# Order of the weight loads around the first input projection of a two-block model on one core

## What was changed

In the stage ahead of the projection, the load of the first later modulation tile gives way to the load of the second tile of `w_in`. In the projection, the loads go on with the third tile, and both modulation tiles are loaded behind the sixth. VectorE makes both sums at the head of its last pass, behind the norms of the fifth tile, in place of before and behind the splits of the second tile.

```diff
             sp.wait_ge(env.w_used, 2)
-            pieces.load_tile(sp, d["ada_w"], LATER[0] * W, W, by_dve=True)
+            pieces.load_tile(sp, d["w_in"], W)
...
-            for j in range(1, len(cols)):
+            for j in range(2, len(cols)):
                 pieces.load_tile(sp, d["w_in"], j * W, cols[j])
-                if j == 1:
-                    pieces.load_tile(sp, d["ada_w"], LATER[1] * W, W, by_dve=True)
+            for n in range(2):
+                pieces.load_tile(sp, d["ada_w"], LATER[n] * W, W, by_dve=True)
...
-            modulate(env, pieces, dve, step, mod, c_act, 0)
             for m in range(2):
                 pieces.split(dve)
-            modulate(env, pieces, dve, step, mod, c_act, 1)
             for j in range(len(cols)):
+                if j == len(cols) - 1:
+                    modulate(env, pieces, dve, step, mod, c_act, 0)
+                    modulate(env, pieces, dve, step, mod, c_act, 1)
                 at = 0
```

## What the kernel has to compute

```python
cond = jax.nn.silu(c)
mod = (cond @ ada_w[l] + ada_b[l])[:, None, :]
sh1, sc1, g1, sh2, sc2, g2 = jnp.split(mod, 6, axis=-1)
h = rms_norm(x, ln1_g[l]) * (1.0 + sc1) + sh1
...
z = h @ w_in
q_n, kc, vc, ks, vs, kw, vw, g_n, q_m, k_m, v_m = jnp.split(z, points, axis=-1)
qn = rms_norm(_heads(q_n, NSA_HEADS), nsa_q_gain)
```

## Where the time went without the edit

| | |
|---|---|
| median of 3 runs | 3974.54 us |
| the profiled execution | 3971.95 us |
| its span | 3970.2 us |
| mean granted clock of TensorE | 0.927 |
| TensorE busy | 3416.6 us (86%) |
| VectorE busy | 2934.1 us (74%) |
| ScalarE busy | 1404.5 us (35%) |
| rounding of the tiles on this ring, 128x2048 and smaller | 105.0 us in 56, idle before 175.8 us |
| splitting of the same tiles | 125.8 us in 56, idle before 114.4 us |

### Profiler output for the unedited kernel

How to read it: one execution, slowest core, us unless ns; L and a number is a source line. 1 busy time by engine, 2 the same in 40 slices (tenths; PEclk the granted TensorE clock), 3 DMA queues, 4 the chain that set the end, 5 groups by cost and what they waited for, 6 DMA issues and landing times. The chain is left out here.

```text
span 3970.2 us, 41502 instructions
## 1 busy us (share of the span) xinstructions
PE 3416.6 (86%) x14118; PEld 2387.4 (60%) x14118; DVE 2934.1 (74%) x4737; ACT 1404.5 (35%) x1698; POOL 766.5 (19%) x798
## 2 busy tenths in 40 slices
PE   6978893899999999999289998978888988888876
PEld 4766672678877887787278777754443434344432
DVE  4554455799999999998498436448888888888885
ACT  2223321677777777776213344211111111111110
POOL 0000102110000000000100010014444444444442
PEclk8967895899999999999699989989999999999999
DMA  5350013799999999997422401259999999999997
GB/s 213 97 208 0 0 48 120 273 374 372 375 379 374 371 380 377 372 371 289 150 84 86 130 29 43 85 223 420 421 420 410 412 421 407 421 418 404 422 420 324
DMA packets 254228, 1106.00 MB, mean 279 GB/s; under 512 B 21985, under 2 KB 31329, under 8 KB 188225
## 3 DMA queue, kind: packets, MB, share of 16 engines
q1 hardware_dynamic: 166242, 521.50, 36.1%
q0 software_dynamic: 81152, 562.08, 34.4%
q10 hardware_dynamic: 6720, 20.97, 1.3%
HBM read 1071.43 MB, written 33.06 MB: 278 GB/s over the span
## 5 line engine op out<-in xcount | busy, mean ns | idle before, releaser
L2230 PE MATMUL peer_acc<-peer_rows,peer_diag 128*128 128x512 f32 x2048 | 980.9, 627 | 219.4 <-DVE peer_diag L2382 219.1
L1554 DVE TENSOR_TENSOR moe_w_lo<-ring,moe_w_hi 128x2048 fp32r<-128x2048 f32 x384 | 861.6, 2286 | 49.2 <-ACT moe_w_hi L1470 49.1
L2230 PEld LDWEIGHTS peer_acc<-peer_rows,peer_diag 128*128 128x128 f32 x2048 | 389.9, 199 | 747.9 <-issue 413.1
L1470 ACT ACTIVATE moe_w_hi<-ring 128x2048 fp32r<-128x2048 f32 x384 | 716.1, 1922 | 148.1 <-DMA ring<-in_exp_w 66.1
L2165 POOL DMA_INDIRECT peer_rows<-in_peer_uv,peer_ids x512 | 575.6, 1124 | 916.1 <-PE peer_acc L2230 682.9
L2377 DVE CUSTOM_DVE_ANT_0 peer_rows<-peer_rows,peer_h 128x1024 f32<-128x1024 f32 x512 | 618.4, 1223 | 155.5 <-DMA peer_rows<-in_peer_uv,peer_ids 146.4
L2289 ACT ACTIVATE peer_gelu<-peer_dot 128x2 f32<-128x2 f32 x256 | 52.0, 203 | 1128.5 <-DVE peer_dot L2377 1128.5
L1333 POOL COPY moe_col<-slots 128x1 uint32 (+1 forms) x32 | 55.2, 1725 | 966.3 <-PE moe_tp L1362 962.4
L2382 DVE TENSOR_SCALAR peer_diag<-consts_sb,peer_gelu,peer_gates 128x128 f32<-128x128 f32 x512 | 162.1, 394 | 68.4 <-ACT peer_gelu L2289 67.3
L241 DVE TENSOR_TENSOR mix_lo<-ring,mix_hi 128x2048 fp32r<-128x2048 f32 (+1 forms) x56 | 125.8, 2259 | 114.4 <-ACT mix_hi L232 113.9
L1379 PE MATMUL moe_yp<-moe_w_hi,moe_hidt_hi 128*128 128x512 f32 x512 | 167.4, 408 | 2.3 <-DVE moe_hidt_lo L1549 2.2
(11 more groups left out here) (486 smaller groups left out, 6011.3 us busy)
## 6 DMA issues: line engine op xcount, KB each, us to landing
ring<-in_exp_w SPq DMA_DIRECT2D x384, 1024.0 KB, 7.3
ring<-in_w_in SPq DMA_DIRECT2D x38, 1024.0 KB, 5.2
ring<-in_ada_w SPq DMA_DIRECT2D x16, 1024.0 KB, 7.8
y_rows<-moe_y ACTq DMA_DIRECT2D x32, 512.0 KB, 6.9
ring<-in_ada_w SPq DMA_DIRECT2D x4, 2048.0 KB, 17.9
ring<-in_w_out SPq DMA_DIRECT2D x8, 1024.0 KB, 5.0
ring<-in_peer_wq SPq DMA_DIRECT2D x4, 2048.0 KB, 19.4
peer_rows<-in_peer_uv,peer_ids POOLq DMA_INDIRECT x512, 12.5
```

The lines of the kernel that those rows point to most:

```text
L1470: nc.scalar.activation(w_hi[:, slot, :], env.ring[:, slot, :], ACT.Copy).then_inc(hi_done, 1)
L1554: nc.vector.tensor_tensor(w_lo[:, slot, :], env.ring[:, slot, :], w_hi[:, slot, :].bitcast(F32), ALU.subtract).then_inc(lo_done, 1)
L2230: last = nc.tensor.matmul(acc[:, t % 2, q, :], diag[:, n % SL], rows[:, n % SL, D + q * W:D + (q + 1) * W], start=first, stop=final)
```

## Measured

About level: a run takes 0.32% less time than it did.

The changed kernel took 3963.04 us, median of 7 runs (3955.49 to 3967.11), against 3975.27 us for the kernel before (7 runs, 3972.22 to 3976.99). The ratio is 0.9968, with a 95% interval of 0.9957 to 0.9980: about 12 us faster, with 8 to 17 us inside the interval. The forecast was 3968 us in a range of 3964 to 3973 us.

A forecast was written before the change was run, and what follows sets the result against it. TensorE was taken as the projection's bound: about 20 us gained, most given back to the sums, leaving 7 us, less perhaps 1 us for a slow TensorE start. Forecast 3968 us, range 3964 to 3973 us.

The forecast's parts named there:

- the gaps go, about 20 us: Projection stage: with tiles loaded in time, TensorE's two gaps and the slow matmuls behind them go, about 20 us.
- most of it is given back at the stage's end: Projection's end: two modulation sums, 12.7 us, stand behind the norms; the stage ends at about 200 instead of 207 us.
- nothing behind the stage gains more: Stages after the projection: they add nothing to the 7 us by which the projection ends sooner.
- an idle TensorE costs 1 us in the next stage: Start of the next stage: TensorE, idle some 13 us before, may start at the lower clock, costing perhaps 1 us.

## Afterwards

### Why the prediction was right about the stage and wrong about the total

**The main cause of the outcome.** The kernel became 12 us faster (3963.04 against 3975.27 us), and the larger part, about 7 us, is there because TensorE no longer stands still in the first projection. Before, the modulation tiles held places of the ring of four halves, so the second and third weight tiles could only be loaded when the tile before them had been multiplied. TensorE stood still twice for 7.8 us and ran slowly behind each gap (matmuls 0.63 us long in place of 0.40 us). In the new order every tile is there in time. The norms of the fifth tile end at 188.0 us and not at 207.1 us. Of these 19 us the two modulation sums, now alone at the stage's end, take 12.6 us back. A kernel with the new order of weights, but with the second tile loaded no earlier than in the projection stage itself, took 3961.85 us, as fast as the change: it is the order of places in the ring, not the early load, that closes the gaps. The other 5 us, a rough figure, arose in later stages that the change doesn't touch.

**That the gaps go, about 20 us: right.** From the second tile on TensorE worked without a pause at clock 1.00, 22.4 us a tile, and the norms ended 19.1 us sooner.

**That most of it is given back at the stage's end: right.** The forecast had the sums end at 199.7 us; they ended at 200.6 us. It had the weights for the next stage land near 199 us, and they did. It had 7 us left at the stage's end; 6.7 us were left in the first pair of traces, 7.2 us in the mean of three and two traces. With the sums moved under the matmuls, and the weights for the next stage thereby loaded sooner, the next stage began 13.2 us earlier still, and the kernel took 3955.24 us. So that end was indeed set by the sums, but with the weights' landing only 1.5 us behind them.

**That nothing behind the stage gains more: this step failed.** The total was forecast from the changed stage alone, with 1 us of the gain taken off for a slow start of TensorE, and so the range began at 3964 us, 1 us above the measured time. The traces show about 5 us more behind that stage: the compression 0.6 us shorter, the attention 3.1 us, and the way from the store of `h` to the next load 1.4 us, in means of three traces before and two after. The two spans that were compared first differ by only 7.8 us, because the last stage, which gathers expert rows, happened to be 1.6 us longer in the changed kernel's trace.

**That an idle TensorE costs 1 us in the next stage: this step failed too.** TensorE did start the compression slower: the mean granted clock of its first 6 us was 0.51, where it had been 0.72, and its first two products took 2.04 us in place of 1.10 us. Yet the stage took 48.57 us and not 48.97 us. The stage hangs on a later product, 64 matmuls of one column, which waits for a small load and began 8.4 us into the stage, only 0.2 us later than before. It then took 13.03 us in place of 13.63 us; the clock was 0.77 and not 0.70 in the second 6 us. From VectorE's copy of its result to the end of the stage it took 27.1 us in all eight traces.

**What the 5 us are, as far as it was shown.** In the attention stage it is TensorE's clock. In both kernels TensorE is busy, at half clock (1.2 GHz), from a few microseconds after the start of that stage, and the clock then changes several times between this and the full 2.4 GHz (in the first traces 17.4 us at 0.50, 13.7 us at 1.00 and 10.2 us at 0.50 before, against 15.3, 17.1 and 6.8 us after). In the whole stage the clock stood at half for 94.6 and 94.9 us in two traces of the changed kernel and for 99.9 to 107.2 us in three of the kernel before; TensorE was busy for 234.1 us against 236.2 to 240.5 us, and the stage took 275.5 and 275.8 us against 277.4 to 281.3 us. The Trainium skill describes such a clock on its page "TensorE: Matmul & The Clock Gate", in Part 1 under "What's actually happening": a gate lets the array run at half or at full rate, by how busy it has been of late, and the same kernel can see the rise at another place from run to run. The traces agree on the two levels, 0.50 and 1.00, and on the change from run to run, with 100.2, 107.2 and 99.9 us at half clock for one and the same program. That the clock goes by how busy TensorE is cannot be read from the busy time alone: in one trace of the kernel before it was busy for 24 us on end at 0.50. The store of `h` took 8.4, 7.2 and 8.4 us to land in three traces of the kernel before and 6.6 us in both of the changed one. Where it took longer, a packet of instruction loading ran beside it or began at its end; the kernel that loads the second weight tile later has this too, and 7.2 us. So this part is not clearly owed to the new order.

**What stays open.** Why the new order spends less of the attention stage at half clock was not settled. The moment at which the stage starts may count: with nine idle products at the projection's end, which put the start of the next stage back to 209.15 us, the clock stood at half for 99.0 us, near the kernel before, and the attention took 276.5 us, between the two kernels. That kernel took 3970.89 us, a ratio of 0.9993 with an interval (0.9983 to 1.0002) that includes no difference. Chance is not excluded either, as three traces of the kernel before differ by 7 us at half clock. How much of the 5 us the new order brings and how much is luck, no run shows.

### What to carry to other kernels

In a ring of buffers that several streams share, look at who holds the place that the next critical load needs: a stream that is not urgent costs nothing while it runs in the shade, but its place in the ring can take away the double buffering of the urgent one. Work that is moved out of the way must land in another shade; put at the end of a stage it is paid in full, here 12.6 of 19 us. And where a forecast for a long program comes from one stage, widen it by how much the later stages vary between traces of the same kernel.

### What the runs showed of the hardware that was not expected

A stage with the same program took from 277.4 to 281.3 us in three traces of the kernel before, as the granted clock stood at 0.50 for 99.9 to 107.2 us of it; in the longest, TensorE was busy for at least 24 us on end (from 266.2 to 290.2 us) at 0.50. The store of `h`, 2 MB in every kernel, took 8.4, 7.2 and 8.4 us to land before and 6.6 us in both traces after. The DMA view gives the rate in 40 equal slices of a window, and behind it the packets by queue; first the kernel before, 616 to 626 us:

```profile
GB/s 0 0 0 0 0 0 0 246 410 393 426 442 393 410 360 426 393 410 377 442 360 410 442 393 426 328 426 377 0 16 33 33 16 33 16 16 0 0 0 0
q1 hardware_dynamic: 528, 2.10, 52.9%
q8 instruction: 1, 0.02, 0.6%
```

Then the changed kernel, 607 to 616 us:

```profile
GB/s 0 0 0 0 0 0 0 419 419 419 400 382 419 419 419 364 382 455 400 400 419 400 419 400 400 419 400 419 419 328 0 0 0 0 0 0 0 0 0 0
q1 hardware_dynamic: 528, 2.10, 58.2%
```

Both run at some 400 GB/s for about 5 us. Before, traffic at 16 to 33 GB/s follows for another 2 us, and the landing comes behind it. The view before has one packet more, of instruction loading. In the two traces of 8.4 us such a packet ran inside the store (from 621.9 to 622.9 us in the first), and in the two of 7.2 us (one of the kernel before, one with the second weight tile loaded later) it began as the store's last packet ended. In all four traces of 6.6 us it came behind the store. That it made the last packets late is likely, but no run took it away.
